# A final RMSNorm interleaved with the last MLP block, and input loads issued ahead of the weight loads

### What does this kernel compute?

```python
def sq_relu_mlp(h, w1, w2):
    return jnp.square(jax.nn.relu(h @ w1)) @ w2
...
    xp = xp + mc[5] * sq_relu_mlp(hp, mlp_w1[i], mlp_w2[i])
    xs = xs + ms[5] * sq_relu_mlp(hs, mlp_w1[i], mlp_w2[i])
y_prompt = rms_norm(xp, final_norm_g)
y_sample = rms_norm(xs, final_norm_g)
```

### What does the change do?

The final norm becomes `fin_tile(t)`, one tile at a time; the squares alternate between ScalarE and VectorE, and the factor's buffers are a ring of three. Its staging buffer lies behind the MLP's buffers in the arena. The last `w2` block runs with the token tile as outer loop: `fin_tile(0)` is emitted after its tile 1, `fin_tile(1)` after its tile 2, and `fin_tile(2)` after the block. The wait of all engines is gone. At the start the constants and the first input tile are issued before the weights, and POOL waits for that tile before it issues any weight block.

```diff
-    def final_phase(dump=False):
-        AR.reset()
-        yst = AR.f32(3 * 1024).rearrange("p (r n) -> p r n", r=3)
-        b_y = [S.dma_buf(f"yst{i}") for i in range(3)]
-        y_ring = Ring(range(3))
-        for t in range(3):
+    FIN = {}
+
+    def fin_alloc():
+        if "yst" in FIN:
+            return
+        o = 41984
+        FIN["yst"] = arena[:, o // 2:o // 2 + 3 * 2048].bitcast(F32).rearrange("p (r n) -> p r n", r=3)
+        FIN["b_y"] = [S.dma_buf(f"yst{i}") for i in range(3)]
+        FIN["ring"] = Ring(range(3))
+
+    def fin_tile(t, dump=False):
+        def f():
+            yst = FIN["yst"]; b_y = FIN["b_y"]
             sl = tsl(t)
             bk = bank_ring.next()
             for kc in range(8):
                 u = sq_ring.next()
-                act(sqr[:, u, :], xT[:, kc, sl], AF.Square, [b_xT[kc][t]], [b_sq[u]])
+                if kc % 2 == 0:
+                    act(sqr[:, u, :], xT[:, kc, sl], AF.Square, [b_xT[kc][t]], [b_sq[u]])
+                else:
+                    tt(sqr[:, u, :], xT[:, kc, sl], xT[:, kc, sl], ALU.mult, [b_xT[kc][t]], [b_sq[u]])
                 mm(ps[:, bk, :], onesb[:], sqr[:, u, :], kc == 0, kc == 7, [b_sq[u], b_id], [b_ps[bk]], inc=True)
-            ru = rs_ring.next()
-            act(rsr[:, ru, :], ps[:, bk, :], AF.Ln, [b_ps[bk]], [b_rs[ru]], bias=epsb[:, 0:1], scale=1.0 / D)
+            ru = nrs_ring.next()
+            act(rsr[:, ru, :], ps[:, bk, :], AF.Ln, [b_ps[bk], b_id], [b_rs[ru]], bias=epsb[:, 0:1], scale=1.0 / D)
             act(rsr[:, ru, :], rsr[:, ru, :], AF.Exp, [b_rs[ru]], [b_rs[ru]], scale=-0.5)
...
     n00 = norm_items(0, 0)
     steps.append(li_alloc)
+    steps.append(setup_consts)
+    steps.append(li_dma(0))
+    steps.append(lambda: S.wait_tokens("pool", [LI["b"][0].w]))
     steps.append(prefetch)
-    steps.append(setup_consts)
-    steps.append(li_dma(0)); steps.append(li_dma(1))
+    steps.append(li_dma(1))
     steps.append(setup_pt)
...
-    steps.extend(mlp_steps(1, [(1, 10), (1, 11)]))
+    def fin_hook(t):
+        if t == 1:
+            fin_tile(0)()
+        elif t == 2:
+            fin_tile(1)()
+    steps.append(fin_alloc)
+    steps.extend(mlp_steps(1, [(1, 10), (1, 11)], last_hook=fin_hook))
     marks['l1_done'] = len(steps)
-    steps.append(snap("s4"))
-    steps.append(wsnap("s4"))
-    steps.append(final_phase)
+    steps.append(fin_tile(2))
```

More of the change, by code:

```diff
@@ L1204, in final_phase @@
                 tok = t * 512 + j * 128
-                yi = y_ring.next()
+                yi = FIN["ring"].next()
                 for half in range(2):
@@ L1213, in final_phase @@
                 S.dma("sp", dst, yst[:, yi, :], reads=[b_y[yi]])
+        return f
+    def final_phase(dump=False):
+        fin_alloc()
+        for t in range(3):
+            fin_tile(t, dump)()
     epsb = nc.alloc_sbuf_tensor("epsb", [128, 1], F32)
```

### What did one profiled run look like?

One profiled execution on the slowest core, in us unless ns is written; L12 is line 12 of the kernel. 1 busy time (PEld: TensorE's weight loads), 2 busy tenths in 40 slices (PEclk: granted clock), 3 DMA queues, 4 the chain that ended last, 5 costly groups with the idle time before them and its releaser, 6 DMA issues.

```text
span 1695.3 us, 23397 instructions; the slowest of 8 cores (1692.4 to 1695.3 us)
## 1 busy us (share of the span) xinstructions
PE 1387.8 (82%) x7210; PEld 661.7 (39%) x7210; DVE 1019.1 (60%) x1660; ACT 683.0 (40%) x1248; POOL 72.2 (4%) x93
## 2 busy tenths in 40 slices
PE   0578899885999999995777767858855999999986
PEld 0423544442444444442333333433422444444433
DVE  0379344535466666686576576676676566666674
ACT  0476688834411121116453452552546311111114
POOL 1100000000000000010000000000000000000000
PEclk9879999997999999997889889879977999999986
DMA  9660533312343444463122123123121443331003
GB/s 126 190 100 6 95 51 52 50 19 40 51 75 50 75 75 75 75 88 50 38 38 41 48 38 57 32 38 69 32 38 26 70 80 50 50 50 26 1 1 149
DMA packets 86919, 98.00 MB, mean 58 GB/s; under 512 B 3344, under 2 KB 74128, under 8 KB 86800
## 3 DMA queue, kind: packets, MB, share of 16 engines
q0 software_dynamic: 74320, 75.04, 30.0%
q1 hardware_dynamic: 12480, 21.47, 3.8%
HBM read 160.01 MB, written 11.53 MB: 101 GB/s over the span
## 4 chain that ended last, share of the span: by engine, by line
PE 68%; DVE 11%; ACT 9%; issue 8%; DMA 4%; DVEq 0%; ACTq 0%; SPq 0%
PE ps L306 65%; ACT arena L317 3%; DVE arena L321 3%; PE ps L309 2%; DVE xT L330 2%; DVE arena L330 2%; ACT hT L317 2%; DVE tmr L321 2%; ACT smallt L317 2%; ACT rsr L317 1%; ACT L317 1%; DMA arena<-xs 1%; ACT sqr L317 1%; DVE arena L336 1%; DMA ns<-arena 1%
## 5 line engine op out<-in xcount | busy, mean ns | idle before, releaser
L306 PE MATMUL ps<-hT,wsl 128*128 128x512 bf16 x2736 | 638.0, 390 | 6.3 <-DVE arena L330 3.1
L317 ACT ACTIVATE arena<-ps 128x512 bf16<-128x512 f32 (+3 forms) x529 | 304.0, 581 | 625.5 <-PE ps L306 578.1
L330 DVE SCALAR_TENSOR_TENSOR xT<-ps,modT,xT 128x512 f32<-128x512 f32 x504 | 363.4, 748 | 65.8 <-PE ps L306 33.0
L306 PEld LDWEIGHTS ps<-hT,wsl 128*128 128x128 bf16 x2736 | 271.6, 100 | 330.6 <-issue 42.2
L306 PE MATMUL ps<-arena,wsl 128*128 128x512 bf16 x1728 | 389.0, 384 | 8.5 <-DVE wsl L326 6.7
L306 PE MATMUL ps<-arena 128*128 128x256 bf16 (+2 forms) x960 | 216.7, 334 | 95.6 <-ACT arena L317 35.7
L321 DVE TENSOR_TENSOR arena<-arena 128x512 bf16<-128x512 f32 (+2 forms) x236 | 158.4, 672 | 204.7 <-ACT arena L317 198.5
L306 PEld LDWEIGHTS ps<-arena,wsl 128*128 128x128 bf16 x1728 | 168.0, 99 | 223.5 <-issue 35.0
L306 PEld LDWEIGHTS ps<-arena 128*128 128x128 bf16 x960 | 94.9, 105 | 177.9 <-issue 115.6
L317 ACT ACTIVATE arena<-arena 128x512 bf16<-128x512 f32 (+2 forms) x141 | 86.1, 619 | 91.3 <-DVE arena L330 50.4
L306 PE MATMUL ps<-sqr,onesb 128*128 128x512 bf16 x150 | 59.7, 484 | 77.1 <-ACT sqr L317 67.4
(11 more groups left out here) (81 smaller groups left out, 763.0 us busy)
## 6 DMA issues: line engine op xcount, KB each, us to landing
wsl<-w POOLq DMA_DIRECT2D x32, 1024.0 KB, 9.8
wsl<-w_mod POOLq DMA_DIRECT2D x24, 1024.0 KB, 9.5
wsl<-wr POOLq DMA_DIRECT2D x16, 512.0 KB, 6.7
arena<-xs SPq DMA_DIRECT2D x2, 2048.0 KB, 13.6
ns<-arena SPq DMA_DIRECT2D x16, 256.0 KB, 2.2
ys<-arena SPq DMA_DIRECT2D x8, 512.0 KB, 2.9
wsl<-wqkv POOLq DMA_DIRECT2D x3, 1024.0 KB, 12.6
arena<-xp SPq DMA_DIRECT2D x1, 2048.0 KB, 8.6
```

Source lines behind the costliest of these rows:

```text
L306: return S.op("pe", lambda: nc.tensor.matmul(out, lhsT, rhs, start=start, stop=stop), r, w, inc)
L317: return S.op("act", lambda: nc.scalar.activation(out=out, in_=in_, func=func, **kw), r, w)
L330: return S.op("dve", lambda: nc.vector.scalar_tensor_tensor(out=out, in0=in0, scalar=scalar, in1=in1, op0=op0, op1=op1), r, w)
```

### What were the times without the change?

| what | value |
|---|---|
| time, median of 2 runs | 1710.78 us (1704.91 to 1716.64) |
| the profiled execution: its time, its span | 1696.95 us, 1695.3 us |
| cores' spans, mean granted TensorE clock | 1692.4 to 1695.3 us, 0.914 to 0.917 |
| busy: TensorE matmul, VectorE, ScalarE | 82%, 60%, 40% of the span |
| chain that ended last: PE, DVE, ACT, issue, DMA | 68%, 11%, 9%, 8%, 4% |
| 40 to 60 us: PE busy, granted clock | 6.93 us, 1.00 |
| 1560 to 1600 us: PE busy, granted clock | 40.00 us, 1.00 |
| 1640 to 1660 us: PE busy, granted clock | 13.57 us, 0.64 |
| 1660 to 1680 us: PE busy, granted clock | 12.77 us, 0.67 |

### What was expected?

The prediction took the 1,500 us between the two changed ends as bound by TensorE and unchanged. It summed 12 us at the start and 3 us at the end to 15 us, from 1710.8 to 1695 us, range 1677 to 1709.

### Faster or slower?

The kernel now needs 0.56% less time.

| what | before | with the change |
|---|---|---|
| median (before 25 runs, change 26) | 1704.91 us | 1690.03 us |
| ratio, 95% interval | 1 | 0.9944 (0.9921 to 0.9967) |
| profiled execution: time, span of the slowest core | 1696.95, 1695.3 us | 1689.75, 1688.2 us |
| spans of the eight cores | 1692.4 to 1695.3 us | 1670.5 to 1677.6 us on six, 1687.6 and 1688.2 us on cores 4 and 5 |
| mean granted TensorE clock | 0.914 to 0.917 | 0.912 to 0.915 on six, 0.886 and 0.889 on cores 4 and 5 |

A forecast was written before the change was run, and what follows sets the result against it.

The forecast's parts named there:

- The inputs land 25 us earlier: Kernel start: with the weights held back, inputs issued near 16.5 us, first tile landed near 28 us, 25 us earlier.
- only about 12 us of it remain: Kernel start: weights start near 28 us instead of 3, so about 12 of the 25 us remain.
- the landing of the fourth block of adaLN weights: Kernel start: lands near 70 us, after 4 x 8 us and about 10 us of contention; before, its products ended at 83.
- The third tile's matmuls stand behind the first final tile: Kernel end: PE works in order, so the third tile's 32 matmuls cannot fill the first final tile's waits.
- sharing the squares between ScalarE and VectorE: Kernel end, final norm: squares on ScalarE take 4.26 us per tile; sharing saves at most 2, 4 to 6 in all.
- The clock falls in the waits: Kernel end: the third tile's 32 matmuls may run partly at half speed, some 3 us more.
- the forecast's 3 us: Kernel end: the gain taken, from 4 to 6 us saved on squares against some 3 us lost to the clock.
- Sum 15 us: Whole kernel: 12 us at the start plus 3 us at the end, from 1710.8 to about 1695 us.

### Why was the forecast right in its sum, and where its terms were off?

The main cause of the gain is the start. Before the change, seven small constant loads, each waiting for the one before it, stood ahead of the inputs. Five of them took 6.3 to 8.1 us each beside five weight blocks of 1,024 KB, and the inputs were issued only at 41.55 us. With the weights held back the seven take 1.5 to 1.9 us each. The first projection matmul moved from 88.5 to 74.9 us on the mean of eight cores, and the new order of the loads alone, with the old end, took 0.9912 of the time before, as good as the whole change when it was measured again (0.9907). The Trainium skill's page "DMA: Bandwidth & Descriptors", section "Issuing engines are not separate DMA queues", says that loads issued from different engines end up on the same 16 DMA engines and interleave; the trace agrees, with one 16 KB constant at 8.13 us beside the weights and at 1.55 us without them.

- **The inputs land 25 us earlier, but only about 12 us of it remain, because the held-back weights become the new limit.** Right. The first tile landed 30 us earlier on core 7 (22.9 us for 52.8; the forecast said 28), and the start gained 13.6 us. The forecast put the landing of the fourth block of adaLN weights, which the first norm needs, near 70 us; its products began at 63.7 to 68.3 us. The mechanism as it was told, a start of the weights near 28 us and 8 us per block, is only half of it. When the weights were issued some 10 us earlier, with only the constants waited for, the products came 1 us earlier on the mean (67.5 to 68.3 us, against 67.5 to 69.9 us beside it). The DMA engines are full from 15 us on (share 0.98 to 1.17), which fits a limit set by the volume of the input tiles and weight blocks; no run changed that volume. In the 10 us before, they are nearly idle (0.11, against 1.06 in the kernel before): that idle time is what the new order still pays.
- **The third tile's matmuls stand behind the first final tile and fill none of its waits.** Right: they began 15.7 us after that tile's first statistics matmul (1610.00 to 1625.71 on core 7), and with the three final tiles put after the block the end took 95.3 us against 95.0.
- **Hence interleaving brings little, and sharing the squares between ScalarE and VectorE saves up to 2 us per tile, 4 to 6 us in all.** This step failed. In the third final tile, where no square runs ahead, the shared squares took 4.04 us from the first square to the logarithm and ScalarE alone 4.87 us: 0.8 us less and not 2. In the first two tiles, interleaved, sharing cost time. With all squares back on ScalarE, and all else as in the change, the first logarithm came 0.95 us earlier and the second tile took 0.64 us less; the third took 0.45 us more; the whole end took 93.3 us against 95.0, and the kernel 0.9883 of before. The trace shows why: VectorE writes the last residual updates, so its squares queue behind them, where ScalarE was free and had four squares ready while TensorE was still in the second tile. The forecast also left out that squares can run ahead once the wait of all engines is gone. Of the 3 us that the shared squares gained without interleaving (98.3 to 95.3), 2 came before the first logarithm, where two squares now ran ahead; how much of them is the wait and how much the sharing no run separates.
- **The clock falls in the waits, and the third tile's matmuls lose some 3 us.** Not so. On core 7 they took 7.07 us for 32, 0.22 us each, as before. The granted clock of that stretch was 1.00 (2.4 GHz), although it was 0.78 in the stretch before, where TensorE was busy for 9.79 of 15.70 us. On cores 4 and 5, the slowest ones, they took 7.49 and 7.65 us. That the end gained the forecast's 3 us (2.7 and 3.3 us) is luck: a gain put too high and a loss that did not come cancelled.
- **Sum 15 us.** In a second measurement of the whole change 15.0 us were found (1697.04 to 1682.06). In the first measurement only 0.56% (about 9.5 us of 1700) arrived. There, in the profiled execution, two cores ran the retention stage at a granted clock of 0.73 and 0.74 (860 to 1030 us) where core 7 had 0.84, and their middle took 1516 to 1517 us where the other six took 1503.5 to 1508.3. The forecast had no term for that. The one execution of 27 without such a loss took 1680.32 us. What set it off is open. The profiles of the new load order alone, of the change without interleaving and of the whole change when measured again have no such pair; the profile of the change with the weights held back 10 us less has two, at other times. Of the kernel before, 13 of 25 executions in the first measurement took 1696.45 to 1704.91 us, which leaves little room for a loss of 10 us, so the change may have a part in it.

The predicted time, 1695 us, is close to the measured 1690.03 partly by luck. Its starting point, 1710.8 us, was the median of only two runs, 14 us above the 1696.95 us of the profiled execution. From there the same 15 us would have led to about 1682 us, which is what the second measurement found, and 8 us under the median here: too high a start and the loss of clock cancelled.

### What carries over to other kernels?

Small loads that wait for each other should not run beside bulk loads; but when the bulk is held back for them, it becomes the next limit. Here the time in which the DMA engines stood idle counted for more than when the bulk started; constants that do not wait for each other were not tried. When a norm is moved into the block before it, give its first operations to the engine that is idle there, and not to the one that still writes the block's results; share them only where nothing can run ahead (here the last tile, which was not tried alone). Put every part of a combined change back alone: here leaving one part out made the end 1.7 us shorter.

### What did the runs show of the hardware that was not expected?

In the first measurement of the change, pairs of cores of one die ran at a lower mean clock than the others: in 13 of 27 executions one of the pairs 4 and 5 or 6 and 7, in 13 both. In the profiled execution it is cores 4 and 5. Core 5 had 0.74 and 0.72 granted from 860 to 1030 and from 1100 to 1270 us, against 0.84 and 0.83 on core 7; later, in the dense MLP from 1300 to 1600 us, with TensorE busy all the time, both had 1.00. The Trainium skill's page "TensorE: Matmul & The Clock Gate", section "Seeing it yourself", describes a peak-current limit that takes a whole die down under dense matmuls. This profile differs on both points: two cores of a die and not four, and the retention stage, in which TensorE was busy for 131.64 of 170 us on core 5, and not the dense one. With the weights held back 10 us less, cores 2 and 3 had 0.81 from 1580 to 1600 us, in the dense MLP, with TensorE busy for 19.82 and 20.00 of the 20 us, and cores 0 and 1 had 1.00 there: again a pair, but in the dense stage. Whether it is that limit, no run shows.
